# Transposing gathered rows and activations on VectorE in 32x32 blocks in a mixture-of-experts decoder step

**Profile.** One profiled execution on the slowest core, in us unless ns is written; L12 is line 12 of the kernel. 1 busy time (PEld: TensorE's weight loads), 2 busy tenths in 40 slices (PEclk: granted clock), 3 DMA queues, 4 the chain that ended last, 5 costly groups with the idle time before them and its releaser, 6 DMA issues.

```text
span 1441.0 us, 37226 instructions
## 1 busy us (share of the span) xinstructions
PE 1365.8 (95%) x15914; PEld 722.2 (50%) x15915; DVE 265.2 (18%) x542; ACT 262.6 (18%) x586; POOL 312.2 (22%) x319
## 2 busy tenths in 40 slices
PE   5999779989899999999999999999999999999993
PEld 5999558985344444444444444444444444444441
DVE  4323674264110000000000110000000000110001
ACT  5433683140000010001000100010001000110012
POOL 1100000004522222222222222222222222222112
PEclk9999799998999999999999999999999999999997
DMA  8523404646999999999999999999999999999995
GB/s 245 158 79 116 132 30 165 240 164 235 382 393 399 401 395 403 396 393 393 401 398 398 398 401 400 397 400 400 393 394 395 400 398 399 398 403 399 381 383 162
DMA packets 104043, 476.26 MB, mean 331 GB/s; under 512 B 14158, under 2 KB 39370, under 8 KB 54737
## 3 DMA queue, kind: packets, MB, share of 16 engines
q1 hardware_dynamic: 81769, 443.39, 77.6%
q0 software_dynamic: 22224, 32.16, 9.4%
HBM read 457.02 MB, written 22.34 MB: 333 GB/s over the span
## 4 chain that ended last, share of the span: by engine, by line
PE 88%; DVE 3%; DMA 3%; ACT 2%; issue 1%; POOL 1%; SPq 1%; POOLq 0%; DVEq 0%; ACTq 0%
PE ps L1806 45%; PE ps L1829 23%; PE ps L1506 10%; PE ps L1782 3%; PE ps L1812 1%; PE ps L1632 1%; DMA raw<-cache_v 1%; DMA arena<-h_rows,idx 1%; PE ps L1682 1%; DMA raw<-w_in 1%; SPq L461 1%; DVE arena L1180 0%; DMA cst<-c_misc 0%; DVE stats L1184 0%; DVE raw L1486 0%
## 5 line engine op out<-in xcount | busy, mean ns | idle before, releaser
L1806 PE MATMUL ps<-raw,arena 128*32 128x512 f32 x4464 | 491.1, 593 | 1.7 <-ACT arena L987 1.7
L1806 PEld LDWEIGHTS ps<-raw,arena 128*32 128x32 f32 x4464 | 142.1, 110 | 309.0 <-issue 303.7
L640 POOL DMA_INDIRECT sum_rows<-arena,idx_s x84 | 132.8, 1581 | 500.7 <-issue 500.7
L1382 DVE TENSOR_SCALAR arena<-ps 128x512 f32<-128x512 f32 x64 | 32.7, 552 | 913.8 <-PE ps L1812 913.8
L1829 PE MATMUL ps<-raw,act_t 128*32 128x256 f32 x3072 | 171.6, 379 | 0.9 <-ACT act_t L970 0.9
L1829 PE MATMUL ps<-arena,act_t 128*32 128x256 f32 x3072 | 171.6, 379 | 0.0
L1806 PE MATMUL ps<-arena 128*32 128x512 f32 x1488 | 165.3, 592 | 0.0
L1829 PEld LDWEIGHTS ps<-raw,act_t 128*32 128x32 f32 x3072 | 99.7, 110 | 66.9 <-ACT act_t L970 1.1
L1829 PEld LDWEIGHTS ps<-arena,act_t 128*32 128x32 f32 x3072 | 99.8, 110 | 66.3
L630 POOL DMA_INDIRECT arena<-h_rows,idx_g x84 | 87.8, 1046 | 154.5 <-issue 154.5
L1506 PE MATMUL ps<-hi,t_hi 128*128 128x256 f32 x400 | 116.2, 291 | 3.6 <-ACT raw L807 2.2
(11 more groups left out here) (259 smaller groups left out, 977.1 us busy)
## 6 DMA issues: line engine op xcount, KB each, us to landing
raw<-w SPq DMA_DIRECT2D x256, 1024.0 KB, 7.3
arena<-w SPq DMA_DIRECT2D x128, 1024.0 KB
raw<-w_in SPq DMA_DIRECT2D x8, 1024.0 KB, 5.6
raw<-cache_k SPq DMA_DIRECT2D x32, 256.0 KB, 4.9
raw<-cache_v SPq DMA_DIRECT2D x32, 256.0 KB, 5.7
raw<-w_out SPq DMA_DIRECT2D x4, 1024.0 KB, 5.2
raw<-x_prompt SPq DMA_DIRECT2D x4, 512.0 KB, 4.1
arena<-x_prompt POOLq DMA_DIRECT2D x4, 512.0 KB, 5.8
```

What stands on the lines that cost most here:

```text
L640: pool.indirect_dma_start(out=y_quarters, out_offset=bass.IndirectOffsetOnAxis(ap=rows_of[:, i:i + 1], axis=0), in_=y_sb[:, i, :], in_offs ...
L1382: v.tensor_scalar(dst, src[:, 1], 1.0 + LIMIT, 1.0 - LIMIT, ALU.min, ALU.max).then_inc(s_l, 1)
L1806: last = pe.matmul(ps[TR * b:TR * b + TR, i, :], x_of[:, at:at + TR], w[:, 512 * b:512 * b + 512], start=j == 0, stop=False, tile_position ...
```

**Starting point.**

| | before |
|---|---|
| measured time, median of 3 | 1444.29 us (1442.17 to 1448.02) |
| profiled execution, its own time | 1443.15 us |
| its span in the trace | 1441.0 us |
| TensorE busy | 1365.8 us, 95% |
| VectorE busy | 265.2 us, 18% |
| ScalarE busy | 262.6 us, 18% |
| GpSimd busy | 312.2 us, 22% |
| `w1` matmuls, L1806 (share of the chain that ended last) | 45% |
| `w2` matmuls, L1829 (share of that chain) | 23% |
| transposes, L1782 (share of that chain) | 3% |
| bytes moved by DMA | 476.26 MB, mean 331 GB/s |

**Computes.**

```python
a = xe @ w1[e] + b1[e]                     # w1[e]: 1024 x 2048 f32
glu = jnp.minimum(a[:, 0::2], SWIGLU_LIMIT)
lin = jnp.clip(a[:, 1::2], -SWIGLU_LIMIT, SWIGLU_LIMIT)
act = glu * jax.nn.sigmoid(SWIGLU_ALPHA * glu) * (lin + 1.0)
return act @ w2[e] + b2[e]                 # w2[e]: 1024 x 1024 f32
...
y = jnp.zeros((N + 1, D), jnp.float32).at[row_tok].add(yb.astype(jnp.float32) * row_gate[:, None])
```

**Patch.** VectorE's 32x32 block transpose takes the place of the transposes on TensorE and of both copies out of PSUM. A block transpose keeps the four partition groups apart, so partition p holds features 8p to 8p+7 afterwards (in eight column blocks of 32 rows), and the weights are loaded to match: chunk k of `w1` has row 8p+k on partition p instead of row 128k+p, and chunk k of `w2` rows 8p+2k and 8p+2k+1 instead of 256k+2p and 256k+2p+1. Each row piece stays 8 KB; the pieces of a chunk now lie 64 KB (`w1`) or 32 KB (`w2`) apart instead of side by side. The turned activations are written once `w2` of the expert before has ended, the turned rows once `w1` has. The rows of the first two experts, instead of the first three, are gathered by one-hot products; the gather runs two experts ahead instead of three; and the stores of h come after the slot table.

```diff
...
 NROWS = NTOK + P
-FIRST = 3
+FIRST = 2
...
         s_gi = sem("gather_issued")
-        s_xt, s_xe = sem("rows_transposed"), sem("rows_out")
+        s_xe = sem("rows_transposed")
         s_cz, s_pos, s_put, s_tl2, s_tix = sem("slot_table_cleared"), sem("slot_places"), sem("slot_entries_stored"), sem("slot_table_loaded"), sem("slot_indices")
...
         s_b1 = sem("lin_bias_raised")
-        s_at, s_ae = sem("act_transposed"), sem("act_rows_out")
+        s_ae = sem("act_transposed")
         s_ye, s_sca = sem("y_out"), sem("rows_scattered")
...
                 if second_half:
-                    src = a["w2"][0][bass.ds(e, 1), QD * k:QD * k + QD, :].rearrange("a (p k) n -> p (a k) n", k=2)
+                    src = a["w2"][0][bass.ds(e, 1)].rearrange("a (p k) n -> (a p) k n", k=KT)[:, 2 * k:2 * k + 2, :]
                     dst = raw_at(ck.raw_slot(j)).rearrange("p (k n) -> p k n", k=2)
                 else:
-                    src = a["w1"][0][bass.ds(e, 1), P * k:P * k + P, :].rearrange("a p n -> (a p) n")
+                    src = a["w1"][0][bass.ds(e, 1)].rearrange("a (p k) n -> (a p) k n", k=KT)[:, k, :]
                     dst = raw_at(ck.raw_slot(j))
...
                 if not isinstance(m, int) or m > 0:
-                    pool.wait_ge(s_xt, before)
+                    pool.wait_ge(s_xe, before)
                     pool.wait_ge(s_gat, m * SCA)
...
             pool.wait_ge(s_cz, 16)
-            put_entries(0)
-            pool.wait_ge(s_w2a, NT)
-            for t, (r, n) in enumerate(TILES):
-                pool.dma_start(y_dram[r:r + n, :], h_res[0:n, SLOT_H[t], :]).then_inc(s_hd, 16)
-            put_entries(1)
-            put_entries(4)
-            pool.wait_ge(s_ixe, 3)
-            gather(2, idx[:, 2], 2)
-            put_entries(2)
-            put_entries(3)
+            for t in range(NT):
+                put_entries(t)
             pool.wait_ge(s_put, 16 * TOPK * NT)
...
                                slots_dram.rearrange("(t n) b -> t (n b)", t=TR)).then_inc(s_tl2, 16)
+            pool.wait_ge(s_w2a, NT)
+            for t, (r, n) in enumerate(TILES):
+                pool.dma_start(y_dram[r:r + n, :], h_res[0:n, SLOT_H[t], :]).then_inc(s_hd, 16)
             pool.wait_ge(s_tix, 1)
-            gather(3, idx_t[:, 3], 3)
+            gather(2, idx_t[:, 2], 2)
             pool.wait_ge(s_hd, 16 * NT)
...
-            with pool.Fori(1, NE - 3) as n:
+            with pool.Fori(1, NE - 2) as n:
                 pool.wait_ge(s_sca, n * SCA - SCA)
...
                 scatter(n - 1, idx_s)
-                pool.wait_ge(s_gat, n * SCA + 3 * SCA)
-                copy_rows(idx_g, n + 3, n * 2)
-                gather(n + 3, idx_g, n + 3)
-            last = 2 * (NE - 4) + 1
-            for m in range(NE - 4, NE):
+                pool.wait_ge(s_gat, n * SCA + 2 * SCA)
+                copy_rows(idx_g, n + 2, n * 2)
+                gather(n + 2, idx_g, n + 2)
+            last = 2 * (NE - 3) + 1
+            for m in range(NE - 3, NE):
                 scatter(m, idx_t[:, m])
...
-            def act_rows_out(m):
-                act_e.wait_ge(s_at, m + 1)
-                act_e.activation(act_t[:], ps[:, 4:6, :].rearrange("p b n -> p (b n)")[:, 0:TW], ACT.Copy).then_inc(s_ae, 1)
-
             def selector(e, w1_done):
...
                 if half == 0 and (not isinstance(m, int) or m > 0):
-                    act_e.wait_ge(s_at, m)
+                    act_e.wait_ge(s_ae, m)
                 if half == 1:
...
                     selector(n + 1, ck.number(0) - PRO)
-                act_rows_out(n)
                 gated(n + 1, 0, ck.number(W1C) - PRO)
...
             y_out(NE - 2, W1C + PER * (NE - 1), table[:, NE - 2, :, 1])
-            act_rows_out(NE - 1)
             y_out(NE - 1, PER * NE, table[:, NE - 1, :, 1])
...
                 gated(i + NE, 1, ck.number(W1C) - PRO)
-                act_rows_out(i + NE)
                 act_e.wait_ge(s_gs, i + (FIRST + 1))
...
-            def rows_out(m, w1_done, dst):
-
-                v.wait_ge(s_xt, m + 1)
+            def blocks_turned(dst, src):
+
+                return v.transpose(dst.rearrange("p (i c t) -> p i c t", i=TT, t=TR), src.rearrange("p i (f c) -> p i c f", c=KT))
+
+            def x_rows(m, w1_done, dst):
+
+                v.wait_ge(s_gat, m * SCA + SCA)
                 if w1_done is not None:
                     v.wait_ge(s_pc, w1_done)
-                v.tensor_copy(dst, ps[:, 6:8, :].rearrange("p b n -> p (b n)")[:, 0:TW]).then_inc(s_xe, 1)
+                blocks_turned(dst, xg).then_inc(s_xe, 1)
+
+            def act_rows(m, w2_done, dst=act_t[:]):
+
+                v.wait_ge(s_ac, m * 2 + 2)
+                if w2_done is not None:
+                    v.wait_ge(s_pc, w2_done)
+                blocks_turned(dst, act.rearrange("p (i n) -> p i n", i=TT)).then_inc(s_ae, 1)
...
             w2_bias(2)
-            rows_out(0, None, first_t)
+            x_rows(0, None, first_t)
             w2_bias(3)
-            make_onehot(2)
             slot_places()
-            first_indices(2)
+            x_rows(1, None, x_t)
             w2_bias(4)
-            rows_out(1, None, x_t)
             gating(0, W1C)
+            act_rows(0, None)
...
                 gating(n + 1, ck.number(W1C) - PRO)
-                rows_out(n + 2, ck.number(W1C) - PRO, x_t)
+                x_rows(n + 2, None, x_t)
+                act_rows(n + 1, ck.number(PER) - PRO)
...
             gating(NE - 1, W1C + PER * (NE - 2) + W1C)
+            act_rows(NE - 1, None, x_t)
...
                 indices(i + FIRST, FIRST, i + after)
-                rows_out(i + NE, None, x_t)
+                x_rows(i + NE, None, x_t)
                 gating(i + NE, ck.number(W1C) - PRO)
+                act_rows(i + NE, None)
                 v.wait_ge(s_sca, i * SCA + SCA * (NE + 1))
...
-            def halves_transposed(source, to, wait, value, done):
-                pe.wait_ge(wait, value)
-                for j in range(2):
-                    for i in range(TT):
-                        at = P * (TT * j + i)
-                        last = pe.transpose(ps[:, to + at // 512, at % 512:at % 512 + P], source(i, j), ident)
-                last.then_inc(done, 1)
-
-            def x_transposes(m, gathered):
-                if not isinstance(m, int) or m > 0:
-                    pe.wait_ge(s_xe, m)
-                halves_transposed(lambda i, j: xg[:, i, P * j:P * j + P], 6, s_gat, gathered * SCA, s_xt)
-
-            def act_transposes(m):
-                pairs = act.rearrange("p (i c k) -> p i k c", i=TT, k=2)
-                halves_transposed(lambda i, j: pairs[:, i, j, :], 4, s_ac, m * 2 + 2, s_at)
-
             def w1(ck, j, m, selected, rows_ready, x_of=x_t):
-                g, half = j // 2, j % 2
                 if j == 0:
...
                 for i in range(TT):
-                    at = P * (TT * half + i) + TR * g
+                    at = TR * (KT * i + j)
                     for b in range(G):
...
-            def w2(ck, j, m):
+            def w2(ck, j, m, act_of=act_t):
                 g = j % 4
...
                     for i in range(TT):
-                        at = P * (TT * half + i) + TR * g
+                        at = TR * (KT * i + 2 * g + half)
                         for b in range(G):
                             col = D * half + QD * b
-                            last = pe.matmul(ps[TR * b:TR * b + TR, 3 + i, 0:QD], act_t[:, at:at + TR], w[:, col:col + QD],
+                            last = pe.matmul(ps[TR * b:TR * b + TR, 3 + i, 0:QD], act_of[:, at:at + TR], w[:, col:col + QD],
                                              start=g == 0 and half == 0, stop=g == W2C - 1 and half == 1, tile_position=(0, TR * b))
...
             w2_bias(3)
-            pe.wait_ge(s_ixe, 2)
-            x_transposes(0, 1)
             pe.wait_ge(s_w2a, 3)
...
             for j in range(W1C):
-                if j == 6:
-                    pe.wait_ge(s_ixe, 3)
-                    x_transposes(1, 2)
                 w1(start, j, 0, 1, 1, first_t)
-                if j == 2:
-                    index_product(2, vals[:, :, 2, :])
                 if j == 3:
...
-            def body(n, more=True):
+            def body(n):
                 ck = Chunks(PRO + W1C, n)
                 for j in range(W1C):
-                    if j == 4:
-                        if not isinstance(n, int):
-                            pe.wait_ge(s_ye, n)
-                        elif n:
-                            pe.wait_ge(s_ye, n)
-                        act_transposes(n)
-                        if more:
-                            x_transposes(n + 2, n + 3)
                     w1(ck, j, n + 1, n + 2, n + 2)
...
             body(0)
-            with pe.Fori(1, NE - 2) as n:
+            with pe.Fori(1, NE - 1) as n:
                 body(n)
-            body(NE - 2, False)
             tail = Chunks(PRO + W1C + PER * (NE - 1), 0)
```

(8 more changed lines are left out.)

**Effect.** Faster: a run takes 1.4% less time than it did.

| | before | after |
|---|---|---|
| measured time, median | 1446.15 us (4 runs, 1442.17 to 1449.04) | 1424.53 us (4 runs, 1423.48 to 1425.96) |
| ratio, 95% interval | | 0.986 (0.984 to 0.988) |
| profiled execution, its own time | 1443.15 us | 1425.96 us |
| its span | 1441.0 us | 1424.2 us |

The change makes the kernel 1.4% faster: the ratio gives about 20 us, and the medians lie 21.6 us apart. 1401 us were predicted, about 43 us less than before, so the direction was right and a little less than half of the forecast came. The prediction gave a chance of 0.77 to a gain of more than 2% and 0.08 to a time within 2% of before; it was the latter that came.

The account below looks back on a forecast made before the run. TensorE was taken to set the round of about 33.3 us; thirty rounds gave 47.1 us, half sets about 1, loop end about 1.9, together 50 us or 1394 us. Some might be lost to loads: 1401 us predicted, range 1388 to 1440.

Parts of the forecast that it names:

- what the transposes cost: Middle of each expert-loop round: twelve transposes hold TensorE 1.57 us; removing them saves 47.1 us over thirty full rounds.
- VectorE does not bind: Expert loop: VectorE loses a 0.95 us copy, gets two block transposes of 1 to 2 us each, off TensorE's path.
- the wait: End of the loop: of TensorE's 3.45 us, the 1.56 us wait for results stays and about 1.9 us go.
- the rate the loads could reach: Expert loop: a 31.7 us round needs 420 GB/s; slices show 405 to 434 after gathers and scatters, 290 to 366 around scatters.
- the likeliest case: Whole kernel: nearer the full gain of 50 us (1394 us) than the 25 us left if loads bind.
- 410 GB/s: Expert loop, if loads bind at this mean rate: a round of 32.5 us, 25 us saved, 1419 us.
- some 6 us to spare in the ring: Weight loads in the loop: a load lands 7.1 us after issue; the ring allows about five chunks, 13 us.
- The rival named as the strongest: Weight loads: 8 KB pieces 64 KB apart read slower; at 380 GB/s round 35 us, time 1495 us; any slowdown 0.15.

**Why the prediction was too large.**

**The main cause.** Over a round of the expert loop the transfers were within 2% of their limit already, beside a full TensorE, and the change relieves only TensorE. The loop has to move about 13.3 MB per expert (12.6 MB of weights, the rest gathers and scatters). It ran at 397 to 399 GB/s before the change and runs at 405 to 406 GB/s after it, and no more was to be had: with two thirds of most `w1` matmuls left out, so that TensorE was idle almost a quarter of the time and about five loads were in flight instead of 2.6, the DMA still moved 405 GB/s, a round took 32.81 us against 32.79 us in the changed kernel, and the time was 1421.2 against 1424.5 us. With one of twelve megabytes of weights per expert not loaded, and TensorE's work untouched, TensorE waited for no load, a round took 31.61 us, which is the full gain of the loop, and the kernel 1391.9 us. So the loads took back the difference: about 1.2 us of a round (32.79 - 31.61). Whether the DMA engines or the memory set this limit was not tested.

**Right: what the transposes cost.** The prediction put the transposes on TensorE at 1.57 us per round, all of it on TensorE's path. With a twelfth of the weights not loaded a round falls from 33.28 to 31.61 us, 1.67 us as a mean over 17 rounds (1.71 us in a full round, 33.32 - 31.61). The removal is worth slightly more than was counted.

**Right: VectorE does not bind.** A block transpose of a 128x768 tile was put at 1 to 2 us and takes 1.61 us, and from 425 us to the end of the loop TensorE never waits for VectorE's. At the end of the loop the wait was to fall from 3.45 us to about 1.6; it was 1.61 us.

**Wrong: the rate the loads could reach.** This is the step that failed, and it is a term's size. The prediction worked out rightly that a round without transposes needs 420 GB/s, saw slices of 405 to 434 GB/s outside the gathers and scatters, and put the likeliest case near the full gain. But those slices are the best stretch of a round (from 820 to 837 us they run from 390 to 453, not 405 to 434), and it moved 419 GB/s on the mean, so that even this stretch fell short of the 420. The same view showed 290 to 366 GB/s around the scatters, and every round has both. What a round can have is the mean over both, and that mean is 405 to 406 GB/s, only 2% above the rate before. With 410 GB/s, a number that the prediction did name, the same sum gives 32.5 us per round and 1419 us; with the measured 406 it gives 13.3 MB / 406 GB/s = 32.8 us, the round that was measured. Two signs should have led to a closer look: every slice of the loop showed the DMA at 9 tenths or more, and the stretches of the loop had a DMA share of 1.03 at 397 to 399 GB/s. They do not prove the limit (with a twelfth of the weights not loaded the share was still 1.02 to 1.03, at 386 GB/s), but they left no reason to count on 5% more. They were read as harmless, since TensorE never waited for a load and each load had some 6 us to spare in the ring. Both say only that the loads keep up at the present pace, not how much faster they could go. A lead of 6 us lasts about five rounds when each round uses up 1.2 us of it, and the trace of the changed kernel shows this: three rounds from 429.71 to 524.54 us took 31.61 us each, the full gain, with no wait for a load, and the next took 32.71 us.

The gathers and scatters weigh more than their bytes. From 600 to 1380 us of the run with TensorE's work cut they are 15.93 of 316 MB, 5%, and take 9.7% of the 16 engines' time, beside 93.2% for everything on the load queue. The Trainium skill ("DMA: Bandwidth & Descriptors", section "Issuing engines are not separate DMA queues") says that DMAs issued by different engines run on the same 16 DMA engines and interleave; the trace agrees, as the rate of the kernel before falls to 290 to 366 GB/s around the scatters and the sum of both queues' shares is 1.02 there and 1.03 in the changed kernel.

The Trainium skill ("HBM Reference", section "Specifications (TRN2)") puts a core that streams alone at about 425 GB/s, bounded by its 16 DMA engines, and its share with both cores of a pair streaming at about 358. The loop here, on one core, held 405 to 406 GB/s with its gathers and scatters. By the page's 425 GB/s a round of loads would take 31.3 us, an estimate, and the loads would not have bound; the measurement decides.

**Not the cause: the order of the weight rows.** The rival named as the strongest, that pieces of 8 KB lying 64 KB apart read more slowly, is refuted. With the rows loaded as contiguous megabytes again the kernel took 1426.5 us at the same 405 GB/s.

**Missed: a wait ahead of the loop.** The prediction looked at the loop alone. In the changed kernel the gather for the third expert stands behind 2.2 MB of stores of h in GpSimd's queue; its rows come so late that VectorE waits 12.79 us for them and TensorE 6.54 us for VectorE. The first 48 matmul instructions after this wait took 7.68 us, against 5.36 us without the wait, as the granted clock was 0.73 on the mean from 400 to 410 us, so partly at 1.2 instead of 2.4 GHz after TensorE had stood still. Up to the first `w2` the change had gained 3.7 us; at the start of the third expert it was 3.0 us behind. With the gather put ahead of the stores the wait is gone and `w1` starts 4.2 us earlier; the median was 3.8 us lower (1420.8 against 1424.5 us), but the intervals touch, so the size is open. Little of the 4.2 us reached the end of that profile: 1.1 us at the last `w1` bias, 1.9 us at the end of the span. In the changed kernel the DMA moved 422 GB/s from 389 to 407 us, for 6.5 us of which TensorE stood still, and three of the rounds that followed took 31.61 us each; with the gather first they took 34.80, 32.23 and 32.82 us, with waits for loads. So most of what TensorE lost ahead of the loop came back, as the transfers bound what followed. That the loads got ahead during the wait is the likely reason, not a tested one.

**What to carry to other kernels.**

An engine that never waits for its loads does not prove that the loads have room. Before forecasting a gain on the engine that sets the pace, divide the bytes of a round by the shorter time and compare that rate with the mean over a whole round, slow stretches included, not with the best slices; here the room was 2%, and of 1.67 us per round 1.18 were lost. A lead of the loads in the ring puts this off by a few rounds and does not prevent it. To find the limit, take work from the engine and leave the transfers, and look whether the round gets shorter.

**What the runs showed of the hardware.**

- Reading 8 KB pieces 64 or 32 KB apart runs at the same rate as reading contiguous megabytes: 405 GB/s in both orders.
- The DMA share of a stretch stays at 1.02 to 1.03 whether TensorE never waits for a load (386 GB/s with a twelfth of the weights not loaded, 397 to 399 in the kernel before) or is held up by loads (405 GB/s). What told the two apart was the time from issue to landing of a megabyte: 7.0 to 7.3 us in the first case, 12.3 us with the rows in their old order and 13.3 us with TensorE's work cut in the second.
- VectorE turns a 128x768 f32 tile in 32x32 blocks in 1.61 us, against 0.95 us for the copy of a tile of that size out of PSUM.
